# The delta rule's transposed inverse made by transposing X instead of by products of its own

**Profile.** The page is one execution under the profiler, slowest core; times in us unless marked ns, Lnnn a source line. Parts: engine busy times, 40 slices in busy tenths (PEclk is TensorE's granted clock), DMA queues, the critical chain, the costliest instruction groups (busy, mean ns, idle before and its releaser), DMA issues. The chain is left out here.

```text
span 3635.6 us, 42884 instructions
## 1 busy us (share of the span) xinstructions
PE 3277.4 (90%) x15804; PEld 2506.6 (69%) x15805; DVE 1373.2 (38%) x1912; ACT 1084.0 (30%) x1717; POOL 624.0 (17%) x488
## 2 busy tenths in 40 slices
PE   5899999999599999988999999899799499999970
PEld 4677888888489999976777777777688344444430
DVE  6544386477334444432232222334222411111117
ACT  3455211111133333323434343336332011111113
POOL 3110111111322212201101010034322100001004
PEclk8999999999799999998999999999899599999995
DMA  2211211120222323223121211643232456896429
GB/s 111 90 57 66 70 59 68 65 81 35 86 86 80 96 84 81 83 76 147 62 79 64 79 61 39 210 150 123 104 118 104 170 196 235 316 347 241 167 116 375
DMA packets 164061, 443.15 MB, mean 122 GB/s; under 512 B 13361, under 2 KB 70721, under 8 KB 147937
## 3 DMA queue, kind: packets, MB, share of 16 engines
q1 hardware_dynamic: 137760, 345.90, 28.0%
q0 software_dynamic: 16928, 61.52, 4.5%
q10 hardware_dynamic: 9216, 33.56, 2.3%
HBM read 310.12 MB, written 130.81 MB: 121 GB/s over the span
## 5 line engine op out<-in xcount | busy, mean ns | idle before, releaser
L145 PE MATMUL front_pp<-h_hi,front_w_hi 128*128 128x512 f32 (+1 forms) x1152 | 455.7, 396 | 27.5 <-POOL h_lo L483 27.5
L146 PE MATMUL front_pp<-h_lo,front_w_hi 128*128 128x512 f32 (+1 forms) x1152 | 451.6, 392 | 0.0
L147 PE MATMUL front_pp<-h_hi,front_w_lo 128*128 128x512 f32 (+1 forms) x1152 | 451.4, 392 | 0.0
L2134 PE MATMUL moe_pu<-moe_wa,moe_xT 128*128 x832 | 368.3, 596 | 4.6 <-issue 2.9
L583 DVE SCALAR_TENSOR_TENSOR front_work<-front_work,front_taps 128x2048 f32<-128x2048 f32 x120 | 312.4, 2604 | 4.3
L2134 PEld LDWEIGHTS moe_pu<-moe_wa,moe_xT 128*128 128x128 f32 x832 | 158.8, 191 | 205.0 <-issue 205.0
L145 PEld LDWEIGHTS front_pp<-h_hi,front_w_hi 128*128 128x128 f32 (+1 forms) x1152 | 217.3, 189 | 77.4 <-POOL h_lo L483 20.2
L146 PEld LDWEIGHTS front_pp<-h_lo,front_w_hi 128*128 128x128 f32 (+1 forms) x1152 | 217.3, 189 | 48.1 <-issue 1.9
L147 PEld LDWEIGHTS front_pp<-h_hi,front_w_lo 128*128 128x128 f32 (+1 forms) x1152 | 217.2, 189 | 47.2
L487 POOL TENSOR_TENSOR front_w_lo<-front_raw,front_w_hi 128x1024 fp32r<-128x1024 f32 x37 | 110.7, 2993 | 701.4 <-ACT front_w_hi L379 701.4
L2153 PE MATMUL moe_py<-moe_wb,moe_prodT 128*128 x416 | 194.8, 611 | 37.5 <-issue 24.7
(11 more groups left out here) (341 smaller groups left out, 6106.3 us busy)
## 6 DMA issues: line engine op xcount, KB each, us to landing
moe_wa<-in_w_dram SPq DMA_DIRECT2D x32, 2048.0 KB, 11.0
moe_wb<-in_w_dram SPq DMA_DIRECT2D x32, 1024.0 KB, 6.9
y_blocks<-moe_y ACTq DMA_DIRECT2D x52, 512.0 KB, 6.0
mix_gate<-wide SPq DMA_DIRECT2D x48, 512.0 KB, 3.9
wide<-front_work SPq DMA_DIRECT2D x20, 1024.0 KB, 6.4
front_raw<-in_w_blocks_dram SPq DMA_DIRECT2D x37, 512.0 KB, 4.3
kept<-front_work SPq DMA_DIRECT2D x12, 1024.0 KB, 6.4
delta_qkv<-kept SPq DMA_DIRECT2D x48, 256.0 KB, 11.6
```

Source lines behind the costliest of these rows:

```text
L145: eng.matmul(out, w_hi(k), x_hi(k), start=(k == 0), stop=False)
L146: eng.matmul(out, w_hi(k), x_lo(k), start=False, stop=False)
L147: last = eng.matmul(out, w_lo(k), x_hi(k), start=False, stop=(k == n - 1))
L2134: last = pe.matmul(pu[:, p, :], xT[:, p, k * P:(k + 1) * P], wa[:, bass.ds(slot, 1), k, :].rearrange("p a n -> p (a n)"), start=(k == 0), ...
```

**Old kernel.**

| what | before |
|---|---|
| device time, median (lowest to highest) | 3637.35 us (3635.1 to 3637.62) |
| the profiled execution's own time | 3637.21 us |
| its span | 3635.6 us |
| TensorE busy over the span | 3277.4 us (90%) |
| VectorE, ScalarE busy over the span | 1373.2 us (38%), 1084.0 us (30%) |
| X copied in under its mask (L1353), one | 737 ns |
| M copied by ScalarE (L1198), one of 128 x 512 | 596 ns |
| VectorE's waits for TensorE ahead of X (L1353) | 218.1 us in 78 waits |

**Reference program.**

```python
a_mat = jnp.where(strict, jnp.einsum("bhncd,bhnsd->bhncs", kb, k) * decay, 0.0)
lhs = a_mat + jnp.eye(CHUNK, dtype=f32)
rhs = jnp.concatenate([vb, kb * jnp.exp(gc)[..., None]], axis=-1)
sol = lax.linalg.triangular_solve(lhs, rhs, left_side=True, lower=True, unit_diagonal=True)
u, w = sol[..., :dv], sol[..., dv:]
...
v_new = ui - jnp.einsum("bhck,bhkv->bhcv", wi, state)
o = (jnp.einsum("bhck,bhkv->bhcv", qi * jnp.exp(gi)[..., None], state)
     + jnp.einsum("bhcs,bhsv->bhcv", ai, v_new))
```

**Change tried.** In levels 1 to 5 `outer` makes X alone. Behind the next level's `middle`, TensorE transposes X into the bank p1, and VectorE copies it over the whole of Y without a mask. Level 6 makes Y by products as before. The gate products stand as 6, 6, 6 at the head of a round and 5 and 4 in each level (before: 8, 8, 8 and 6 and 2). The output's turn moves from level 4 to level 5, and two of ScalarE's copies of gate sums move behind `copy_m` of level 1 and level 4.

```diff
@@ -983,7 +983,7 @@
 
         W, E, eg, osq = b_row, dif, g_row, on
         ins, z_in, dn_in, o_out = ph.sems("ins", 2), ph.sem("z_in"), ph.sem("dn_in"), ph.sems("o_out", 2)
-        names = ("made", "q_read", "ks", "gram", "turned_k", "turned_v", "vn", "nA", "m_done", "x_mm", "y_mm", "o_acc", "pv", "o_turned",
+        names = ("made", "q_read", "ks", "gram", "turned_k", "turned_v", "vn", "nA", "m_done", "x_mm", "x_turned", "y_mm", "o_acc", "pv", "o_turned",
                  "expd", "kd", "vn_copied", "m_copied", "osq_done", "sd_done",
                  "masked", "qs_ready", "init_x", "init_y", "s_decayed",
                  "small_in", "dif_done", "r_half", "r_done", "nat", "pt_done", "nbeg_done", "x_step", "y_step", "kvb", "S_ready", "ssq_done", "rs_done",
@@ -1127,11 +1127,17 @@
                 p = n % 2
                 pe.wait_ge(e["m_copied"], n * ND + l)
                 pe.wait_ge(e["y_step"], n * NY + l)
+                if l < ND:
+                    each(pe, p0, Y[:, p, :, :], M).then_inc(e["x_mm"], 1)
+                else:
+                    each(pe, p1, M, Y[:, p, :, :]).then_inc(e["y_mm"], 1)
+
+            def turn_x(n, l):
+
+                pe.wait_ge(e["y_step"], n * NY + l)
                 if l == 1:
                     pe.wait_ge(e["pt_done"], n + 1)
-                if l < ND:
-                    each(pe, p0, Y[:, p, :, :], M).then_inc(e["x_mm"], 1)
-                each(pe, p1, M, Y[:, p, :, :]).then_inc(e["y_mm"], 1)
+                turn(pe, p1, X).then_inc(e["x_turned"], 1)
 
             def turn_o(t, n):
                 pe.wait_ge(e["on_done"], t + 1)
@@ -1149,21 +1155,23 @@
                     turn_o(t, n)
                     break
                 gram(n)
-                stream.products(pe, 8)
+                stream.products(pe, 6)
                 if t >= 0:
                     new_values(t)
                 turn_a(n)
-                stream.products(pe, 8)
+                stream.products(pe, 6)
                 turn_v(n)
                 if t >= 0:
                     use_values(t)
-                stream.products(pe, 8)
+                stream.products(pe, 6)
                 for l in range(1, LEVELS):
                     middle(n, l)
-                    stream.products(pe, 6)
+                    if l > 1:
+                        turn_x(n, l - 1)
+                    stream.products(pe, 5)
                     outer(n, l)
-                    stream.products(pe, 2)
-                    if l == 4 and t >= 0:
+                    stream.products(pe, 4)
+                    if l == 5 and t >= 0:
                         turn_o(t, n)
 
         @block.scalar
@@ -1193,8 +1201,10 @@
 
             def copy_m(n, l):
                 act.wait_ge(e["m_done"], n * ND + l)
-                if n * ND + l > 1:
-                    act.wait_ge(e["y_mm"], n * ND + l - 1)
+                if l > 1:
+                    act.wait_ge(e["x_mm"], n * (ND - 1) + l - 1)
+                elif n:
+                    act.wait_ge(e["y_mm"], n)
                 act.activation(M[:, :, :], p2[:, :, :], ACT.Copy).then_inc(e["m_copied"], 1)
 
             def square(t):
@@ -1224,16 +1234,16 @@
                 key_part(n)
                 if t >= 0:
                     copy_values(t)
-                stream.copy(act, GROUPS * r)
                 copy_m(n, 1)
                 if t >= 0:
                     square(t)
+                stream.copy(act, GROUPS * r)
                 copy_m(n, 2)
                 if t >= 0:
                     deviation(t)
                 copy_m(n, 3)
+                copy_m(n, 4)
                 stream.copy(act, GROUPS * r + 1)
-                copy_m(n, 4)
                 copy_m(n, 5)
                 if n + 1 < NT:
                     decay(n + 1)
@@ -1351,9 +1361,13 @@
                     dve.wait_ge(e["x_mm"], n * (ND - 1) + l)
                     dve.wait_ge(e["x_step"], n * NX + l)
                     dve.copy_predicated(X[:, :, :], mask(c.below, l), p0[:, :, :]).then_inc(e["x_step"], 1)
-                dve.wait_ge(e["y_mm"], n * ND + l)
-                dve.wait_ge(e["y_step"], n * NY + l)
-                dve.copy_predicated(Y[:, n % 2, :, :], mask(c.above, l), p1[:, :, :]).then_inc(e["y_step"], 1)
+                    dve.wait_ge(e["x_turned"], n * (ND - 1) + l)
+                    dve.wait_ge(e["y_step"], n * NY + l)
+                    dve.tensor_copy(Y[:, n % 2, :, :], p1[:, :, :]).then_inc(e["y_step"], 1)
+                else:
+                    dve.wait_ge(e["y_mm"], n + 1)
+                    dve.wait_ge(e["y_step"], n * NY + l)
+                    dve.copy_predicated(Y[:, n % 2, :, :], mask(c.above, l), p1[:, :, :]).then_inc(e["y_step"], 1)
 
             def residual(t):
                 p = t % 2
```

**Predicted.** TensorE, busy in all 200 us of 200 mid-stage, was taken to bound the stage. About 32 us of shorter work less 9 us of waits for X gave 23 us, hence 3613 us, 3603 to 3627 with 8 chances in 10.

**Outcome.** New time over old: 0.9919, so faster.

| what | before | after |
|---|---|---|
| device time, median (lowest to highest) | 3637.48 us (3635.1 to 3638.26) | 3607.45 us (3606.94 to 3608.48) |
| ratio after to before (95% interval) | | 0.9919 (0.9904 to 0.9934) |
| span of the profiled execution | 3635.6 us | 3605.8 us |
| first gram product to the end of round 0 | 60.44 us | 56.73 us |
| each of the 15 rounds after it, mean | 39.89 us | 38.26 us |

A forecast was written before the change was run, and what follows sets the result against it.

The forecast's parts named there:

- TensorE sets the pace, and work taken from it counts in full: Delta-rule stage: TensorE is busy in all 200.00 us of 200, so its saved work counts fully unless new waits appear.
- A level saves 0.42 us: Levels 1 to 5: four products (0.85 us) become four transposes (0.43 us); about 34 us in all, 32 us showing.
- X has less cover, and TensorE waits about 0.15 us for it in four levels: Behind each outer group: 1.83 us of work covers X, ready at 1.83 plus 0.15 us wake-up; costs 9 us over 15 tiles.
- The turned X is copied to Y in time: Turned X to copied Y takes about 1.4 us against 1.6 us of TensorE work, so it just fits.
- A sum of 23 us, nothing more from round 0 and nothing from what only moves: Whole stage: 32 us less 9 us; round 0 has TensorE waiting for masks, and the gate products only move.
- The way to a slower kernel, Y queueing behind VectorE's other work: VectorE's copy of Y queues, both legs wait 0.6 us a level, 54 us against 32, 3659 us; slower by over 0.2%: 0.05.

**Why the prediction came out 6 us short.**

The main cause of the measured gain is the shorter work of TensorE: four products a level replaced by four transposes, on an engine that was busy in all 200 us of 200. With the products put back, and all else as changed, the kernel took 3628.25 us instead of 3607.45 us, 20.8 of the 29 us that separate the changed kernel from the kernel before (3636.31 us as it ran beside the experiments). By the two traces it is 23.1 us: 22.6 us in the 15 rounds and 0.5 us in round 0. This gain needs the moved places: with the transposes but everything else in its old place the kernel took 3649.61 us, more than the kernel before. The other 8.1 us came with the moved places themselves. One of them, a copy on ScalarE, brought 7.1 us when it was moved alone in the kernel before.

- **TensorE sets the pace, and work taken from it counts in full.** Right. Mid-stage it is as full after as before, at full granted clock, and only new waits took anything back.
- **A level saves 0.42 us.** Right in size: 0.44 us. Two kernels in which TensorE waits for nothing in a round, with the same 72 gate products, give it: with the products put back a round took 39.76 us, with the transposes and five gate products behind four of the outer groups 37.55 us, 2.21 us for five levels.
- **X has less cover, and TensorE waits about 0.15 us for it in four levels.** Right in size, 0.18 us, and in part by luck. The changed kernel's round of 38.26 us went to 37.55 us once one gate product more stood in those four places. But the 0.15 us were the time from a finished X to TensorE's work on it, an estimate with no row behind it; that time was 0.06 us (1222.99 to 1223.05 us in one level). With it the next group starts 0.06 to 0.09 us late. The other 0.10 us had no term: the transposes come later behind a group that waited (0.99 us after its start instead of 0.89 us). The fifth level, with the output's turn behind it, had no wait, as said.
- **The turned X is copied to Y in time.** Right, narrowly: in level 3 of one round Y ended 0.12 us ahead of the loads that need it, and no weight load waits for Y in the changed kernel's list of waits.
- **A sum of 23 us, nothing more from round 0 and nothing from what only moves.** Here the prediction fell short. For the shorter work the sum held: 1.50 us a round were to be saved (2.1 us of work in five levels less 0.6 us of waits for X), and from 39.76 us with the products put back to 38.26 us it is 1.50 us. (From 3637 us the sum leads to 3614 us, 1 us above the 3613 us predicted.) But the prediction put round 0's waiting down to the masks alone and gave the moved places no term, and by the traces they brought 5.2 us: 2.0 us in the 15 rounds (39.89 to 39.76 us each) and 3.2 us in round 0. In the kernel before, ScalarE had the next gate weights ahead of the copy of M in level 4. In round 0 these came late from DRAM, and TensorE waited 4.76 us and then ran at half clock for 5.0 us. Moving that one copy behind M, in the kernel before and with nothing else changed, brought 7.1 us (3629.24 us, ratio 0.9979, 0.9970 to 0.9989), 5.3 us of it in round 0 by the trace. The moved places together bring less there: with the products put back round 0 took 57.26 us instead of 60.44 us, TensorE still waited 2.25 us and its clock still fell to half. The shorter work adds 0.5 us (56.73 us).
- **The way to a slower kernel, Y queueing behind VectorE's other work.** It did not come about in the changed kernel. A near relation did with the old places: there GpSimd's subtraction held VectorE's small copies, so that X, not Y, was late and TensorE waited 1.32 us in every second round.

What is not settled: of the 8.1 us of the moved places the traces show 5.2 us in the stage, and the rest is no larger than the differences between executions of the same code outside it. Which of the places the transposes need, the gate products, the output's turn or ScalarE's two copies, was not tested one by one.

**What to carry to other kernels.**

On a full engine, price a replacement by start-to-start times in the trace, and then ask what the removed work was covering: here the second product group had also hidden VectorE's copy of X, and with two filler products behind the outer group, as before, instead of four the transposes brought no gain (3649.61 us, some 9 us of it from GpSimd holding VectorE's copies). An in-order queue turns a late load into a wait for everything behind it, so the copy that the critical engine needs belongs ahead of the work that waits for DRAM. Once the waits are listed by releaser, moving one filler per wait is a cheap next step: one more gate product behind four of the outer groups gave another 11 us (3607.45 to 3596.11 us).

**What the runs showed of the hardware.**

- A VectorE copy of 128 x 4 elements from SBUF to SBUF took 1.47 us instead of 0.16 us when GpSimd was in a 2.38 us subtraction, and ended with it; a masked copy (0.74 us) and a copy from PSUM (0.69 us) beside such operations kept their time. The Trainium skill ("SBUF — State Buffer", section "Who interferes with whom") says that such copies can take a pair of ports that VectorE shares with GpSimd, and that whoever issues first holds it for the whole instruction and blocks the other. The trace agrees: GpSimd's subtraction began first, and the copy took 1.47 us, to its end.
- A float32 transpose of 128 x 128 and a matmul record of a float32 product have nearly the same duration (273 and 275 ns), but the product is recorded as two matmuls, and from start to start four products take 0.81 to 0.89 us and four transposes 0.35 to 0.43 us. The Trainium skill ("TensorE: Matmul & The Clock Gate", section "Part 4: PE-mode transpose") gives about 275 ns for one bf16 transpose in a kernel. The float32 transposes of this trace have that duration too (273 ns), and what a group costs here is less than half of four such durations.
- A wait of 4.76 us on TensorE was followed by 5.0 us of work at a granted clock of 0.50, one of 2.50 us by a stretch at 0.50 too (1004.4 to 1007.4 us of the changed kernel), and one of 1.66 us by none. So the first cost more than its own length: a group took 1.87 us instead of 0.89 us.
